# Splits, norms and gate rows around an RG-LRU, and the operands of the first modulation, in a hybrid Hyena / mLSTM / RG-LRU block

## The chip, the cores and the metric

The kernel runs on one core of a Trainium2 chip. The metric is device time in microseconds of one execution, lower is better. A core has TensorE (matmuls, shown as PE, and its weight loads, shown as PEld), VectorE (DVE), ScalarE (ACT), GpSimd (POOL) and SyncE (SP), which here only issues DMAs; each works through an instruction queue of its own, and semaphores join them.

## The reference

One layer of a backbone with model width D = 1024 for L = 2048 latent tokens and 256 context tokens, which run through the same input weights as a prefix and hand their final scan states on. Cut to what matters:

```python
mod   = (silu(c)     @ ada_w + ada_b).reshape(B, 1, 6, D)
mod_c = (silu(c_ctx) @ ada_w + ada_b).reshape(1, 1, 6, D)
hx = modulate(x,   norm1_g, mod,   0)     # rmsnorm(t, g) * (1 + m[i + 1]) + m[i]
hc = modulate(ctx, norm1_g, mod_c, 0)
z_ctx, z_lat = hc @ w_in, hx @ w_in       # one input projection for all groups
...
xr = dwconv(zx, rg_conv)                  # RG-LRU, 256 channels, both directions
r, i = sigmoid(gate blocks of xr)
log_a = -8 * r * softplus(-rg_lambda)
a, b = exp(log_a), sqrt(-expm1(2 * log_a)) * (i * xr)     # h[t] = a[t] * h[t-1] + b[t]
...
b = cumsum(log_f); g = b[-1] - b + log_i  # mLSTM, 4 heads of 128, chunks of 128 tokens
S = (q @ k.T) * exp(b_t - b_s + log_i_s - m_t)
...
x = x + mod[2] * (concat(head_rmsnorm of hyena, mlstm, rglru) @ w_out)
x = x + mod[5] * (square(relu(modulate(x, norm2_g, mod, 3) @ mlp_w1)) @ mlp_w2)
out = rmsnorm(x, final_g)
```

The Hyena group (256 channels) is a long convolution over the tokens in row-major order, with filters that a small network with two sine layers makes. The mLSTM reads the tokens in column-major order. Its gates (16 columns of the projection) give, per head and direction, rows over all 2304 tokens: running sums of the forget gates, running maxima, and exponentials of these.

## The kernel before

The program is written by hand, one instruction list per engine. The order of work is fixed by these five lists and by counting semaphores (`wait_ge`, `then_inc`); nothing is planned by a scheduler. The SBUF buffers are views into one array called `arena`, at addresses given in KB, and the eight PSUM banks are `pb`.

**The modulation and the filters, at the start.** TensorE's first work is the two sine layers of the filter network, four fp32 matmuls each, and, between them, four blocks of the first modulation (`ada_block`, L2090). A block multiplies silu(c) and silu(c_ctx), held as two columns per 128 rows (`cvec`), by 512 columns of `ada_w`, 8 matmuls deep. Its result is two rows of 512 in PSUM. ScalarE copies the four pairs of rows to `arow`, and sixteen transposes (`ada_columns`, L2115) turn them into columns. VectorE adds the bias and writes `modT` (L1513). From `modT` come the factors by which the tokens are modulated. The token loop follows: eight fp32 transposes per 128 tokens (L2145), with the filter network's last layer between them.

**Projections.** The columns of `w_in` are done in jobs of 128 columns, in the order of the list `JOBS`: around the change these are rgg0, rgx0, rgg1, o3, rgx1, gates, k0, v0, q0, k1, and the other heads'. A weight tile is split into two f16 parts, first by ScalarE (`split_hi`), then by VectorE (`split_lo`), and a 512-token block is 8 x 3 = 24 matmuls (`project`, L316; `project_chunks`, L325, with tokens as stationary operand). Blocks alternate between PSUM banks 0 and 1; block u waits until block u - 2 has been evicted (`p_ev`). A job has four blocks of latent tokens and one of the 256 context tokens.

**RG-LRU.** It runs in two parts j of 128 channels: convolution over four tokens on VectorE (L1563 to L1567, from the buffer `ZR`), gate matmuls (L2289), gate activations on ScalarE (L1059 to L1065), the scans on VectorE (L1688), a GELU product, and the norm over groups of channels, done in two halves of 1024 tokens. For each half ScalarE squares (L605), TensorE sums over channels with a matrix of ones (L622, two matmuls of 512 columns), ScalarE takes the root (L615), and VectorE scales (L630). Behind part 0 TensorE does two blocks of the next job, the two norm halves, and the other three blocks. Behind part 1 it is the same with k0, the keys of head 0.

**Gate rows of the mLSTM.** The rows lie as 64 partitions x 2304 columns, of which 16 carry data. VectorE makes sums and running maxima (L1706 to L1736), ScalarE takes four exponentials (L1114 to L1117), GpSimd splits one of the results into three bf16 terms over the full tile (L1405 to L1411), and SP copies two of these by eight DMAs into place (L727) for the heads. TensorE turns the others into columns (L2308 to L2321).

**The heads.** For each head: eviction of keys (`keys`, L1092), queries (L1153) and values by ScalarE, the key and query convolutions on VectorE (L1567), decays on ScalarE (L1180, L1200), the states on VectorE (L1800), and TensorE's chunk matmuls (L2349, L2366, L2400 to L2418). In the head loop ScalarE waits for the head's key convolution before it evicts the first query block:

```python
act.wait_ge(S("cv"), 12 + 3 * h + 1)
```

`block_sums` (L2190) is the rest of the modulation, done between other work: `ada_w` as 128 stationary columns, one column of silu(c) moving.

## Time and profile before

| | |
|---|---|
| device time, median of 3 runs | 2682.4 us (2680.49 to 2684.11) |
| the profiled execution | 2685.68 us; span of its instructions 2683.9 us |
| mean granted TensorE clock | 0.976 of full speed |
| PE busy | 2533.0 us, 94% of the span |
| PEld busy (beside PE) | 1387.4 us, 52% |
| DVE busy | 1680.4 us, 63% |
| ACT busy | 983.7 us, 37% |
| POOL busy | 421.0 us, 16% |
| chain that ended last | PE 81%, DVE 8%, ACT 4%, issue 4% |

The busy shares are averages over stages that have different limits. The chain is followed back from the last instruction, at each step to what released it or to the instruction before it on its engine, so its shares tell which engine set the time where. Timelines and chains below have one line for a run of like instructions: start, busy time, engine, line of the code, shape and count; in square brackets stands the idle time of the engine just before, and what ended it.

### The profile page before, as it was taken

Reading aid. Unit: us, or ns where it says so; the run is one execution under the profiler, and the core shown is the slowest. Engines: PE = TensorE matmul, PEld = TensorE weight load, DVE = VectorE, ACT = ScalarE, POOL = GpSimd, SP = SyncE. Lnnn points to the kernel's source line nnn. Section 1 sums busy time; section 2 is a strip of 40 time slices with the busy share of each in tenths; the row PEclk is TensorE's granted clock in tenths of the full one; section 3 lists DMA queues with packets and bytes.
Section 4 is the critical chain, followed back from the end, with each engine's and each line's share of the span. In section 5 each row is a group of like instructions: output and inputs, shape, how many; then the busy total and the mean of one; then the engine's idle time right before and its main releaser. Section 6 shows DMA issues by size and latency. Waiting matters only on the chain.

```text
span 2683.9 us, 37716 instructions
## 1 busy us (share of the span) xinstructions
PE 2533.0 (94%) x14972; PEld 1387.4 (52%) x14972; DVE 1680.4 (63%) x2894; ACT 983.7 (37%) x1886; POOL 421.0 (16%) x370
## 2 busy tenths in 40 slices
PE   7888989997998999989998999999999999999997
PEld 2444656643676868675544444444444444444443
DVE  6851545576977656556578778877866544454445
ACT  3844434457343424233445333423332222122112
POOL 0408446000100000021231110110110000000000
PEclk9999999998999999999999999999999999999999
DMA  7403322100000000040335343434337122212212
GB/s 228 135 19 129 98 91 82 22 22 7 25 20 10 17 18 18 34 111 17 95 102 184 109 146 118 145 111 143 124 123 269 50 80 87 87 44 87 87 59 63
DMA packets 145639, 229.11 MB, mean 85 GB/s; under 512 B 15128, under 2 KB 84248, under 8 KB 140856
## 3 DMA queue, kind: packets, MB, share of 16 engines
q1 hardware_dynamic: 140856, 209.93, 24.2%
q0 software_dynamic: 4608, 16.78, 2.0%
q8 instruction: 119, 1.95, 0.3%
q14 instruction: 56, 0.46, 0.1%
HBM read 163.60 MB, written 62.92 MB: 84 GB/s over the span
## 4 chain that ended last, share of the span: by engine, by line
PE 81%; DVE 8%; ACT 4%; issue 4%; DMA 1%; POOL 1%; SPq 0%; DVEq 0%; ACTq 0%; POOLq 0%
PE pb L2534 24%; PE pb L2471 22%; PE pb L316 12%; PE pb L325 5%; PE pb L2450 3%; PE pb L2400 2%; PE pb L2349 1%; DVE arena L1567 1%; PE pb L2289 1%; PE pb L2417 1%; PE pb L2418 1%; PE pb L295 1%; PE pb L2090 1%; PE pb L2366 1%; PE pb L2182 1%
## 5 line engine op out<-in xcount | busy, mean ns | idle before, releaser
L2534 PE MATMUL pb<-arena 128*128 128x512 f16 x3072 | 667.9, 379 | 0.0
L2471 PE MATMUL pb<-arena 128*128 128x512 f16 (+2 forms) x2760 | 590.2, 375 | 7.4 <-DVE arena L1922 4.1
L2534 PEld LDWEIGHTS pb<-arena 128*128 128x128 f16 x3072 | 300.5, 98 | 362.5
L2054 DVE SCALAR_TENSOR_TENSOR arena<-pb,arena 128x512 f32<-128x512 f32 x512 | 352.7, 691 | 184.8 <-PE pb L2534 184.1
L316 PE MATMUL pb<-arena 128*128 128x512 f16 (+1 forms) x1992 | 424.2, 374 | 16.6 <-ACT arena L1153 5.7
L2471 PEld LDWEIGHTS pb<-arena 128*128 128x128 f16 x2760 | 268.0, 98 | 324.6 <-issue 5.9
L316 PEld LDWEIGHTS pb<-arena 128*128 128x128 f16 x1992 | 196.2, 99 | 243.2 <-issue 21.4
L2029 DVE TENSOR_TENSOR arena<-arena,pb 128x512 f32<-128x512 f32 x224 | 149.4, 684 | 251.1 <-PE pb L2471 251.1
L1305 ACT ACTIVATE arena<-arena 128x512 f32<-128x512 f32 x256 | 160.6, 627 | 172.8 <-DVE arena L2029 168.7
L1305 ACT ACTIVATE arena<-pb 128x512 f32<-128x512 f32 x32 | 19.1, 596 | 511.7 <-PE pb L2471 510.9
L1922 DVE SCALAR_TENSOR_TENSOR arena<-arena 128x512 f16<-128x512 f32 (+1 forms) x144 | 170.6, 1203 | 11.7 <-ACT arena L1252 11.4
L325 PE MATMUL pb<-arena 128*128 128x128 f16 x2880 | 170.2, 219 | 1.9 <-ACT arena L1185 1.9
L325 PEld LDWEIGHTS pb<-arena 128*128 128x128 f16 x2880 | 165.5, 98 | 3.9 <-issue 2.5
L1437 POOL TENSOR_TENSOR arena<-arena 128x1024 f32<-128x1024 f32 x32 | 82.7, 2605 | 479.3 <-DMA arena<-in_mlp_w 479.3
L2450 PE MATMUL pb<-arena 128*128 128x512 f16 x528 | 117.6, 383 | 1.0 <-DVE arena L1863 1.0
L1471 POOL TENSOR_TENSOR rst<-ssq,mhalf 128x2 f32<-128x2 f32 x8 | 5.6, 699 | 690.9 <-DVE ssq L2036 690.9
L1252 ACT ACTIVATE arena<-arena 128x512 f16<-128x512 f32 x112 | 63.4, 622 | 136.5 <-DVE arena L1922 132.6
L1567 DVE SCALAR_TENSOR_TENSOR arena<-arena,cols 128x2048 f32<-128x2048 f32 (+1 forms) x53 | 101.2, 1909 | 1.9
L1427 POOL TENSOR_TENSOR MS<-MS,mhalf 128x1 f32<-128x1 f32 x64 | 37.0, 578 | 387.5 <-DVE MS L1858 387.5
L1180 ACT ACTIVATE arena<-pb,CC 128x128 f32<-128x128 f32 x136 | 48.2, 367 | 112.5 <-PE pb L2344 110.9
L2014 DVE TENSOR_TENSOR arena<-arena 128x512 f16<-128x512 f32 x128 | 87.5, 686 | 2.2 <-ACT arena L1322 2.2
L2450 PEld LDWEIGHTS pb<-arena 128*128 128x128 f16 x528 | 52.0, 99 | 62.3 <-issue 2.4
(320 smaller groups left out, 3203.2 us busy)
## 6 DMA issues: line engine op xcount, KB each, us to landing
w1x<-arena SPq DMA_DIRECT2D x16, 1792.0 KB, 8.8
arena<-w1x SPq DMA_DIRECT2D x16, 1792.0 KB, 9.3
arena<-in_x SPq DMA_DIRECT2D x128, 128.0 KB, 4.1
arena<-in_ada_rest POOLq DMA_DIRECT2D x32, 512.0 KB, 4.0
arena<-in_mlp_w SPq DMA_DIRECT2D x64, 256.0 KB, 3.8
arena<-in_mlp_w SPq DMA_DIRECT2D x16, 1024.0 KB, 6.3
w2x<-arena SPq DMA_DIRECT2D x16, 1024.0 KB, 8.4
arena<-w2x SPq DMA_DIRECT2D x16, 1024.0 KB, 4.9
```

What stands on the lines that cost most here:

```text
L316: mm = pe.matmul(pb[:, bank(jb, b), 0:n], whl[:, (i + 1) % 2, KT * ws + k, :], hT[:, k, hs, t0:t0 + n], start=(k == 0 and m == 0), stop=(k ...
L325: mm = pe.matmul(pb[:, 1 if chunk else bank(jb, b), P * q:P * q + P], lhs, whl[:, (i + 1) % 2, KT * ws + k, :], start=(k == 0 and m == 0), ...
L1305: act.activation(dst, src, func, scale=scale).then_inc(S("u_act"), 1)
L1437: pool.tensor_tensor(v[:, f], v[:, f], m5bc, ALU.mult).then_inc(S("g_add"), 1)
L1567: ins = dve.scalar_tensor_tensor(dst, zz[:, k:k + n], wc[:, k:k + 1], dst, ALU.mult, ALU.add)
L1922: dve.scalar_tensor_tensor(lo, src, WS, hi, ALU.mult, ALU.subtract).then_inc(S("g_lo"), 1)
L2014: dve.tensor_tensor(ACTP[s % 2][:, b, 1, :], CB4[b], ACTP[s % 2][:, b, 0, :], ALU.subtract).then_inc(S("s_lo"), 1)
L2029: dve.tensor_tensor(dst, src, bank(j), ALU.add).then_inc(S("u_c"), 1)
L2054: dve.scalar_tensor_tensor(xs, pb[:, 4 + n % 4, :], 1.0 / (WS * AS), xs, ALU.mult, ALU.add).then_inc(S("acc"), 1)
L2450: mm = pe.matmul(pb[:, 2 * (t % 2) + dh, :], yT[:, k, ys, c0:c0 + P], wop[:, k, ws, BLK * dh:BLK * dh + BLK], start=(k == 0 and m == 0), s ...
L2471: mm = pe.matmul(pb[:, up_bank(g, j), c], W1P[g % 2][WDEST[a]][0][:, ws, P * k:P * k + P], token_op(b, L // 2, c)[:, k, hs, :], start=(k = ...
L2534: mm = pe.matmul(pb[:, 4 + n % 4, :], ACTP[sl][:, 2 * f + th, hs, P * tt:P * tt + P], W2P[sl][:, f, ws, BLK * dh:BLK * dh + BLK], start=(f ...
```

## The change

In the first modulation the operands are exchanged: 128 columns of `ada_w` are the stationary operand, and the two columns of silu are moving. The result arises as columns, in the bank that VectorE reads. `ada_columns`, `arow` and ScalarE's four copies go.

In the RG-LRU's part 0, the split of the gates' weights and three blocks of the next job come ahead of the norm, two behind it. In part 1, two blocks of k0 are cut into quarters (`project_quarter`) and put between the gate matmuls; the other three stand around the norm, and both halves of the split stand ahead of it. The convolution's input `ZR` gets a second buffer for part 1, which then takes the keys of head 0.

In the gate rows two VectorE additions go. Two exponentials of 2304 columns become 18 each, of 128 columns, with the former addend as bias. The row that is split into three bf16 terms is packed by SP through memory (4 stores, 1 load) into 128 partitions x 288 columns; GpSimd splits it there, and SP brings the three terms into place (3 stores, 12 loads).

In head 1 ScalarE evicts the first query block without the wait for the key convolution, and the tanh of the keys, with its wait, moves from behind the first block's eviction to behind the second's.

```diff
@@ -297,6 +295,19 @@
+        def project_quarter(pe, jb, b, part):
+            i, u = jb["i"], unit(jb, b)
+            if part == 0:
+                pe.wait_ge(S("w_split"), i + 1)
+                pe.wait_ge(S("p_ev"), u - 1)
+            for k in (2 * part, 2 * part + 1):
+                for m, (ws, hs) in enumerate(((0, 0), (0, 1), (1, 0))):
+                    mm = pe.matmul(pb[:, u % 2, :], whl[:, (i + 1) % 2, KT * ws + k, :], hT[:, k, hs, BLK * b:BLK * b + BLK],
+                                   start=(k == 0 and m == 0), stop=(k == KT - 1 and m == 2))
+            if part == 3:
+                mm.then_inc(S("p_mm"), 1)
...
@@ -361,7 +372,8 @@
-        ZR = view(163.25, [LT])
+        ZR = [view(163.25, [LT]), view(200, [L + 8])]
+        K0_MM = {12: ((0, 0),), 14: ((0, 1),), 15: ((0, 2),), 16: ((0, 3), (1, 0), (1, 1), (1, 2)), 17: ((1, 3),)}
...
@@ -384,8 +396,9 @@
-        ROWM = view(106, [LT], BF16)
-        ROWL = view(110.5, [LT], BF16)
+        RPC = LT // 8
+        RP = view(179.5, [RPC])
+        RPT = [view(180.625 + 0.5625 * i, [RPC], BF16) for i in range(3)]
...
@@ -598,13 +611,12 @@
-        def half_norm_act(act, y, sq, rs, j, between):
+        def half_norm_act(act, y, sq, rs, j, behind):
-                if e:
-                    between()
+                behind[e]()
...
@@ -614,13 +626,12 @@
-        def half_norm_pe(pe, sq, j):
-            for e, c in enumerate(HALVES):
-                pe.wait_ge(S("nm_sq"), 2 + 2 * j + e + 1)
-                for x in range(2):
-                    b = c.start // BLK + x
-                    pe.matmul(pb[:, 4 + b, :], gones, sq[:, BLK * b:BLK * b + BLK], start=True, stop=True
-                              ).then_inc(S("nm_mm"), 1)
+        def half_norm_pe(pe, sq, j, e):
+            pe.wait_ge(S("nm_sq"), 2 + 2 * j + e + 1)
+            for x in range(2):
+                b = HALVES[e].start // BLK + x
+                pe.matmul(pb[:, 4 + b, :], gones, sq[:, BLK * b:BLK * b + BLK], start=True, stop=True
+                          ).then_inc(S("nm_mm"), 1)
...
@@ -721,10 +732,19 @@
-            for i, term in enumerate((ROWM, ROWL)):
-                sp.wait_ge(S("rs_term"), 3 + i)
+            sp.wait_ge(S("r_rows"), 3)
+            for g in range(4):
+                sp.dma_start(dr["r_flat"][4 * g:4 * g + 4, :], LN[32 * g:32 * g + 4, :]).then_inc(S("rs_in"), 16)
+            sp.wait_ge(S("rs_in"), 16 * 4)
+            sp.wait_ge(S("r_tr"), 4)
+            sp.dma_start(RP, dr["r_flat"].rearrange("r (c k) -> (r c) k", c=8)).then_inc(S("rs_in"), 16)
+            for i, term in enumerate(RPT):
+                sp.wait_ge(S("rs_term"), (2, 4, 5)[i])
+                sp.dma_start(dr["r_terms"][i].rearrange("r (c k) -> (r c) k", c=8), term).then_inc(S("rs_in"), 16)
+            sp.wait_ge(S("rs_in"), 16 * 8)
+            for i in range(3):
-                    sp.dma_start(ROWS[32 * g + 4 * (i + 1):32 * g + 4 * (i + 2), :], term[32 * g:32 * g + 4, :]
+                    sp.dma_start(ROWS[32 * g + 4 * i:32 * g + 4 * (i + 1), :], dr["r_terms"][i, 4 * g:4 * g + 4, :]
...
@@ -865,12 +885,8 @@
-            for b in range(4):
-                if b == 3:
-                    for t in range(2):
-                        token_square(t)
-                act.wait_ge(S("ada_mm"), b + 1)
-                act.activation(arow[0:2, b * BLK:(b + 1) * BLK], pb[0:2, ABK[b], :], ACT.Copy).then_inc(S("ada_ev"), 1)
+            for t in range(2):
+                token_square(t)
...
@@ -987,7 +1003,7 @@
-                    dst, src = ((to_rows(ZR[:, 1:1 + L], b), cr(pb[:, u % 2, :])) if b < NB else
+                    dst, src = ((to_rows(ZR[j][:, 1:1 + L], b), cr(pb[:, u % 2, :])) if b < NB else
...
@@ -996,7 +1012,7 @@
-                        dst, src = ZM[:, 1 + BLK * b:1 + BLK * b + BLK], pb[:, u % 2, :]
+                        dst, src = (ZM if h else ZR[1])[:, 1 + BLK * b:1 + BLK * b + BLK], pb[:, u % 2, :]
...
@@ -1050,6 +1066,8 @@
+                        if j and d and x == 1:
+                            keys(0, (0,))
...
@@ -1069,20 +1087,22 @@
-                if j == 1:
-                    split_hi(act, J["gates"]["i"] + 2)
-                following = (lambda b: x_in(1, b)) if j == 0 else (lambda b: keys(0, b))
-                half_norm_act(act, HS[0][:, 0:L], GG[j], OM[:, 0:L], j, lambda: following((0, 1)))
-                    x_in(1, range(2, NB + 1))
+                    x_in(1, (0, 1))
+                    half_norm_act(act, HS[0][:, 0:L], GG[0], OM[:, 0:L], 0, (lambda: x_in(1, (2,)), lambda: None))
+                    x_in(1, (3, 4))
+                else:
+                    keys(0, (1,))
+                    split_hi(act, J["gates"]["i"] + 2)
+                    keys(0, (2,))
+                    half_norm_act(act, HS[0][:, 0:L], GG[1], OM[:, 0:L], 1, (lambda: keys(0, (3,)), lambda: keys(0, (4,))))
-            keys(0, range(2, NB + 1))
...
@@ -1113,8 +1133,14 @@
-            act.activation(CW[64:128], RR[0:64], ACT.Exp).then_inc(S("r_rows"), 1)
-            act.activation(LN[0:64], LN[0:64], ACT.Exp).then_inc(S("r_rows"), 1)
+            for n in range(NTC):
+                c = slice(P * n, P * n + P)
+                ins = act.activation(CW[64:128, c], CW[0:64, c], ACT.Exp, bias=NL[0:64, n:n + 1])
+            ins.then_inc(S("r_rows"), 1)
+            for n in range(NTC):
+                c = slice(P * n, P * n + P)
+                ins = act.activation(LN[0:64, c], LN[64:128, c], ACT.Exp, bias=M0[64:128, n:n + 1])
+            ins.then_inc(S("r_rows"), 1)
...
@@ -1145,7 +1171,8 @@
-                act.wait_ge(S("cv"), 12 + 3 * h + 1)
+                if h != 1:
+                    act.wait_ge(S("cv"), 12 + 3 * h + 1)
...
@@ -1154,7 +1181,7 @@
-                    if b == 0:
+                    if b == (1 if h == 1 else 0):
...
@@ -1400,15 +1427,16 @@
-            pool.wait_ge(S("r_rows"), 3)
-            pool.tensor_copy(ROWS, LN).then_inc(S("rs_term"), 1)
-            pool.wait_ge(S("rs_term"), 1)
-            pool.tensor_tensor(LN, LN, ROWS, ALU.subtract).then_inc(S("rs_term"), 1)
+            pool.memset(ROWS, 0.0).then_inc(S("rs_term"), 1)
+            pool.wait_ge(S("rs_in"), 16 * 5)
+            pool.tensor_copy(RPT[0], RP).then_inc(S("rs_term"), 1)
-            pool.tensor_copy(ROWM, LN).then_inc(S("rs_term"), 1)
+            pool.tensor_tensor(RP, RP, RPT[0], ALU.subtract).then_inc(S("rs_term"), 1)
-            pool.tensor_tensor(ROWL, LN, ROWM, ALU.subtract).then_inc(S("rs_term"), 1)
+            pool.tensor_copy(RPT[1], RP).then_inc(S("rs_term"), 1)
+            pool.wait_ge(S("rs_term"), 4)
+            pool.tensor_tensor(RPT[2], RP, RPT[1], ALU.subtract).then_inc(S("rs_term"), 1)
...
@@ -1648,12 +1676,13 @@
-                split_lo(dve, J["gates" if j else "rgg1"]["i"])
+                if j == 0:
+                    split_lo(dve, J["rgg1"]["i"])
-                conv(XR[:, 0:L], 4, wc, ZR).then_inc(S("cv"), 1)
+                conv(XR[:, 0:L], 4, wc, ZR[j]).then_inc(S("cv"), 1)
...
@@ -1696,12 +1725,12 @@
+                split_lo(dve, J["gates"]["i"] + 2 * j)
-            split_lo(dve, J["gates"]["i"] + 2)
...
@@ -1729,11 +1758,7 @@
-            ch(dve.tensor_tensor(AR[0:64, :], M0[0:64, :], NL[0:64, :], ALU.add))
-            v = lambda a: a.rearrange("p (n t) -> p n t", t=P)
-            bc = lambda a: a.rearrange("p (n t) -> p n t", t=1).broadcast_to([64, NTC, P])
-            ch(dve.tensor_tensor(v(LN[0:64]), v(LN[64:128]), bc(M0[64:128, :]), ALU.add))
-            dve.tensor_tensor(v(RR[0:64]), v(CW[0:64]), bc(NL[0:64, :]), ALU.add).then_inc(S("r_m"), 1)
+            dve.tensor_tensor(AR[0:64, :], M0[0:64, :], NL[0:64, :], ALU.add).then_inc(S("r_m"), 1)
...
@@ -1755,7 +1780,7 @@
-                conv(KX[:, 0:L], 4, wc, ZK if h == 1 else ZM).then_inc(S("cv"), 1)
+                conv(KX[:, 0:L], 4, wc, (ZR[1], ZK, ZM, ZM)[h]).then_inc(S("cv"), 1)
...
@@ -2086,8 +2111,10 @@
-                for k in range(KT):
-                    mm = pe.matmul(pb[0:2, ABK[b], :], cvec[:, k, :], ada_in[b][:, k, :], start=(k == 0), stop=(k == KT - 1))
+                for i in range(4 * b, 4 * b + 4):
+                    for k in range(KT):
+                        mm = pe.matmul(pb[:, 1, 2 * i:2 * i + 2], ada_in[b][:, k, P * (i % 4):P * (i % 4) + P], cvec[:, k, :],
+                                       start=(k == 0), stop=(k == KT - 1))
...
@@ -2109,13 +2136,6 @@
-            def ada_columns():
-                pe.wait_ge(S("ada_ev"), 4)
-                for i in range(2 * KT):
-                    mm = pe.transpose(pb[:, 1, 2 * i:2 * i + 2], arow[0:2, P * i:P * i + P], ident[0:2, 0:2])
-                mm.then_inc(S("ada_mm"), 1)
...
@@ -2146,7 +2166,6 @@
-                    ada_columns()
...
@@ -2293,12 +2312,20 @@
+                    for b, part in K0_MM.get(v, ()):
+                        project_quarter(pe, J["k0"], b, part)
-                following = J["rgx1" if j == 0 else "k0"]
-                project(pe, following, (0, 1))
-                half_norm_pe(pe, GG[j], j)
-                project(pe, following, range(2, NB + 1))
+                if j == 0:
+                    project(pe, J["rgx1"], (0, 1, 2))
+                    half_norm_pe(pe, GG[0], 0, 0)
+                    half_norm_pe(pe, GG[0], 0, 1)
+                    project(pe, J["rgx1"], (3, 4))
+                else:
+                    project(pe, J["k0"], (2, 3))
+                    half_norm_pe(pe, GG[1], 1, 0)
+                    project(pe, J["k0"], (4,))
+                    half_norm_pe(pe, GG[1], 1, 1)
...
@@ -2355,8 +2382,7 @@
-                        pe.wait_ge(S("rs_in"), 16 * 8)
-                        pe.wait_ge(S("rs_term"), 4)
+                        pe.wait_ge(S("rs_in"), 16 * 20)
...
```

## Rows read from the trace of the kernel before

**Rows 1.** Chain of waits, 21 to 62 us: start us, us, what

```profile
23.45 7.45 PE pb L2090 x16
...
42.03 13.82 PE pb L2090 x32
...
55.86 1.02 PE pb L2145 x8
56.88 1.07 PE pb L2115 x16
...
60.29 0.11 DVE modT L1513
```

**Rows 2.** Chain of waits, 505 to 520 us: the longest run of block sums

```profile
509.32 2.57 PE pb L2190 x24
```

**Rows 3.** Windows: us, busy PE, PEld, DVE, ACT, POOL, then PEclk, DMA

```profile
511.30:512.00 0.70, 0.70 (x7) 0.70 (x7) 0.64 (x1) 0.00 (x0) 0.00 (x0) 1.00 0.11 23
513.00:514.00 1.00, 1.00 (x3) 0.48 (x2) 0.80 (x2) 0.79 (x2) 0.00 (x0) 0.50 0.00 0
279.00:280.20 1.20, 1.20 (x13) 1.20 (x13) 1.13 (x3) 0.64 (x1) 0.00 (x0) 1.00 0.00 0
282.00:283.00 1.00, 1.00 (x7) 1.00 (x7) 0.97 (x3) 0.00 (x0) 0.00 (x0) 0.50 0.00 0
```

**Rows 4.** L2417, an fp32 matmul: ns min/median/max in two stretches, and windows

```profile
L2417 PEld LDWEIGHTS pb<-arena x4: 332/335/338, 774.7 to 775.8; 128*128 128x128 f32 x4
...
L2417 PEld LDWEIGHTS pb<-arena x8: 192/192/192, 781.8 to 788.9; 128*128 128x128 f32 x8
...
774.00:776.00 2.00, 0.88 (x4) 1.01 (x4) 0.50 0.03 8
780.90:783.00 2.10, 0.77 (x4) 0.61 (x4) 1.00 0.00 0
```

**Rows 5.** Timeline of PE: start us, us, instruction, in brackets idle before it

```profile
572.31 3.78 PE L622 MATMUL pb<-arena,conv_consts 128*128 128x512 f32 x4 [3.07 <-ACT arena L605]
...
848.01 13.40 PE L316 MATMUL pb<-arena 128*128 128x512 f16 x48 [5.71 <-ACT arena L1153]
```

**Rows 6.** Chain of waits, 260 to 300 us: two projection blocks

```profile
267.32 10.36 PE pb L316 x48
```

**Rows 7.** Timeline of DVE, columns as in rows 5

```profile
590.25 0.06 DVE L1563 MEMSET arena<- 128x1 f32 x1 [1.18 <-ACT arena L992]
...
671.19 2.60 DVE L630 SCALAR_TENSOR_TENSOR arena<-arena,cols 128x1024 f32<-128x1024 f32 x2 [8.16 <-ACT arena L615]
...
680.85 2.55 DVE L1706 SCALAR_TENSOR_TENSOR arena<-arena 64x2304 f32<-64x2304 f32 x1
...
712.21 2.55 DVE L1735 TENSOR_TENSOR arena<-arena,M 64x2304 f32<-64x2304 f32 x1
...
729.26 11.67 DVE L1567 SCALAR_TENSOR_TENSOR arena<-arena,cols 128x256 f32<-128x256 f32 x3
...
847.90 1.52 DVE L1567 SCALAR_TENSOR_TENSOR arena<-arena,cols 128x256 f32<-128x256 f32 x3
...
862.11 0.06 DVE L1563 MEMSET arena<- 128x1 f32 x1 [7.79 <-ACT arena L1153]
```

**Rows 8.** Timeline of ACT, columns as in rows 5

```profile
614.22 0.47 ACT L1059 ACTIVATE arena<-pb,rbh 128x256 f32<-128x256 f32 x1 [0.60 <-PE pb L2289]
...
721.79 2.12 ACT L1117 ACTIVATE arena<-arena 64x2304 f32<-64x2304 f32 x1
...
758.70 0.63 ACT L1180 ACTIVATE arena<-pb,CC 128x128 f32<-128x128 f32 x2 [1.33 <-DVE arena L1785]
...
769.24 0.63 ACT L1200 ACTIVATE arena<-pb,CC 128x128 f32<-128x128 f32 x2 [1.19 <-PE pb L2366]
```

**Rows 9.** Timeline of SP, and DMA issues of 735 to 760 us

```profile
735.99 7.13 SPq L727 DMA_DIRECT2D arena<-arena  x8
...
arena<-in_gml SPq DMA_DIRECT2D x1, 64.0 KB, 2.9
```

More of the change, by code:

```diff
@@ L144, in program @@
         ada_in = [view(at, [KT, BLK]) for at in (24, 40, 56, 88)]
-        arow = view(104, [2 * D])
-        ABK = (1, 7, 0, 6)
         X1f = view(88, [HYW, FFT2])
@@ L420, in program @@
         MS = sb("MS", [P, 2, 4])
-        ZQ = view(200, [L])
+        ZQ = view(163.25, [L])
         QF = 0.25 * DH ** -0.5
@@ L1510, in modulation @@
             def modulation():
-                dve.wait_ge(S("ada_mm"), 5)
+                dve.wait_ge(S("ada_mm"), 4)
                 mb = col("adab", 0, 2 * KT).rearrange("p (a b) -> p a b", b=1)
@@ L1573, in mod_sums @@
                 r = slice(2 * SUMS[part].start, 2 * SUMS[part].stop)
-                dve.wait_ge(S("ada_mm"), 6 + part)
+                dve.wait_ge(S("ada_mm"), 5 + part)
                 dve.tensor_tensor(modR[:, r], pb[:, SUM_BANK[part], r], col("adab", 2 * KT + r.start, r.stop - r.start), ALU.add
@@ L2654 @@
     for name, shape, dt in (("b_rows", (P, 2 * KT, L // 2), F16), ("b_extra", (P, 3 * 4096), F16), ("o_park", (P, NB, BLK), F32),
+                            ("r_flat", (16, LT), F32), ("r_terms", (3, 16, LT), BF16),
                             ("w1x", (DFF // 256, P, 7, 2 * BLK), F16), ("w2x", (DFF // 256, P, 2, 2, D), F16)):
```

## Prediction

> **What bounds the kernel now.** I read the chain of waits first, from its start, because it shows which engine sets the time of each stretch. From 23 to 56 us TensorE is on it nearly without a break, with the four blocks of the first modulation (L2090) and the sine matmuls between them; then come eight token transposes, the sixteen small transposes of the modulation (L2115), and VectorE's sum at 60.29 [rows 1]. Between the RG-LRU and the first mLSTM head no engine holds the chain for long: the timelines of VectorE and ScalarE show it going from hand to hand through gates, norm, mLSTM rows and key convolution. Behind them the chain is TensorE's loops, one after the other, so what is won or lost ahead moves the end by as much. Last I read the granted clock by stretch, because the change makes TensorE's matmuls thin.
>
> **The exchanged operands.** Before, a block is 8 fp32 matmuls with 2 stationary columns and 512 moving ones; the trace shows an fp32 matmul as two records, 64 for four blocks, and 32 of them take 13.82 us, 0.43 each [rows 1]. After, a block is 32 matmuls with 128 stationary columns and 2 moving ones: 256 records. The nearest rows are the block sums, 24 records with 128 stationary columns and one moving: 2.57 us, 0.107 each [rows 2]. At that rate 256 take 27.4 us against 27.6, so nothing is won. The sixteen small transposes go (1.07 us), and ScalarE's four copies of the rows with them, of which the chain shows none.
>
> The clock decides. Both long runs of block sums begin at 2.4 GHz and end at 1.2 GHz, though TensorE and its weight loads are busy for 100% of the stretch: the granted clock reads 1.00 up to 512 and 0.50 from 513, and 1.00 up to 280.2 and 0.50 at 282 [rows 3]. The records follow one another there without a gap. So these thin matmuls did not hold the clock up, and the new blocks hold ten times as many. At 0.50 an fp32 weight load takes 335 ns, at 1.00 192 [rows 4]. A thin record is then priced between 0.107 us (the load hides its growth) and 0.25 (all 143 ns of it show); I take 0.213, half the rate, for the growth of the load is nearest to that. Beside this: the Trainium skill, "TensorE: Matmul & The Clock Gate", section "LDWEIGHTS (loading the stationary operand)", gives a load as its columns over 1.2 in ns, 107 for 128 columns, and does not tell the levels of the clock apart; by it 256 loads take 27.3 us at either. The block sums at full clock agree with it, the 335 ns do not.
>
> 256 x 0.213 = 54.6 us. The four sine matmuls of the second layer stand between the blocks; at the lower level two such matmuls take 3.78 us [rows 5], so 7.6 for four. VectorE's sine work fits beside the blocks. From 23.45 the blocks then end at 85.6. The sine matmuls can lift the clock for a while: each lift gives back what a run of block sums shows, 24 x 0.106 = 2.5 us, with none to three of them; I take two, 5 us: 80.6. Before, the blocks ended at 55.86, so 24.8 us are lost. From there to the modulation's sum it took 4.43 us, 3.4 without L2115; at half clock up to twice that; I take 5.6, another 1.2. **Front: 26.0 us lost**, bounds 20 and 31. The two token squares that ScalarE does earlier hide behind the blocks, and win nothing.
>
> **RG-LRU order.** Part 0: the weight split and three of five blocks of the next projection go ahead of the norm; its last two follow behind. VectorE's convolution had waited for the last of five evictions at 590.25 [rows 7]; now the norm ends last, an estimated 3.3 us earlier. TensorE has moved one block (24 matmuls at 10.36/48 [rows 6], 5.2 us) into its waits for the norm, so the gates projection ends 5.2 us earlier, 7.1 if the norm's matmuls also find the full clock (half of their 3.78 [rows 5]). The first gate activation moves from 614.22 [rows 8]: 5.7 won. In part 1, eight quarter blocks of the key projection (6 matmuls, 1.3 us each) go between the gate matmuls. TensorE waits there for ScalarE's gate activations, and four of the eight stand where ScalarE waits for the scan; I price them at zero. Without that cover each costs up to 1.3 us. The first key eviction hides in the same wait.
>
> The second norm: VectorE waited 8.16 us for ScalarE [rows 7]. The norm's two matmuls ran cold, 3.78 where full clock takes half [rows 5], 1.9; two key evictions stood in between, of which I put 0.4 on the chain: 2.3 won. The split that stood behind the norm, between 671.19 and 680.85 [rows 7], goes ahead of it into that wait: 0.9 won.
>
> **Packed rows.** Two VectorE adds of 2.55 ahead of ScalarE's exponentials go: 5.1 won [rows 7]. In return two Exp of 2304 columns, 2.12 each, become 36 of 128 columns with the addend as their bias. Two such Exp back to back take 0.63 and one some 0.36, so each more costs 0.27 [rows 8]: 9.7 against 4.2, 5.5 lost. Bounds: nothing (by columns alone) and 8.6 (0.36 each, no overlap); the pair is the nearest row. GpSimd's four passes shrink from 2304 columns to 288. Three VectorE instructions of 256 columns had taken 11.67 us beside them, which take 1.52 where GpSimd is idle [rows 7]. That stall ended at 758.70, where ScalarE waited 1.33 for VectorE [rows 8]. Next late is TensorE's run of k1, whose end lay little before: 2.3 won, between the 1.3 of the wait and, if TensorE too were early, the 10.2 of the stall. The new DMAs: 4 stores, 1 load, 3 stores and 12 loads on SP's queue; behind them stand only one gain row and the next head's weights. Eight took 7.13 us to issue and a small load 2.9 to land [rows 9]; 20 take 17.8, with four landings in series 29.4. From the end of the exponentials, some 715, that is 744, and the heads, at 769.24 before [rows 8], need the rows at about 758. Zero, with some 13 us to spare. **Sum: 5.7 + 2.3 + 0.9 + 5.1 - 5.5 + 2.3 = 10.8 won**, bounds 8 and 16.
>
> **Head 1.** ScalarE no longer waits for the key convolution before it evicts the first query block, so TensorE's wait of 5.71 at 848.01 goes [rows 5], and the cold run behind it: 13.40 for two blocks that take 10.36 at full clock [rows 6]. That is 8.7 at TensorE. VectorE's query convolution, which had waited 7.79 at 862.11 [rows 7], now starts behind VectorE's own key work, 7.8 earlier, and is what ends last. **7.8 won**, bounds 5.7 and 8.7.
>
> **Sum.** 26.0 - 10.8 - 7.8 = 7.4 us lost. The profiled execution took 2685.7 (span 2683.9 and 1.8 around it): 2693.1. It stands 3.3 above the median of 2682.4, so on the scale of medians 2689.8.
>
> **Rivals.** *The clock holds.* If the runs of block sums lost it for another reason, the blocks take 27.4 us and the front wins about 1.5: 2685.7 - 1.5 - 18.6 = 2665.6, 2662.3 by medians, faster by 0.75%. For it speaks that TensorE is never idle there; against it that both runs fell in the same way. It decides in the front alone: the gains outweigh the loss by 5.4 us once the upper level gives back 18 us of the 54.6 instead of 5. Chance 0.15. Behind it stands the Trainium skill, "TensorE: Matmul & The Clock Gate", section "What's actually happening": the gate follows how busy TensorE has been; read by the busy column it would stay open, and the two stretches so far disagree.
>
> *The small exponentials don't overlap.* They then cost 8.6 instead of 5.5, and TensorE, which waits for them, starts its next block cold, as at 848.01 (some 1.7 more): 12.2 lost in all, 2694.6 by medians. For it: their sources lie in SBUF and each has a bias column; against it the pair at 0.63. Chance 0.17.
>
> *The packed rows come late.* Each us beyond the 13 is paid by the heads in full; landings of 8 us instead of 2.9 take 20 more, so 7 are paid: 2697 by medians. For it: four landings in series; against it the 2.9. Chance 0.03.
>
> **How the numbers follow.** No difference means here less than 0.2%, 5.4 us, about what a measurement of this kernel can tell. The forecast has 0.65, with a range of its own from 2681 to 2698: the front's 20 to 31 against gains of 14 to 25, which will not all fall to one side. Of it 0.38 is slower, 0.26 within, 0.01 faster; the exponentials give 0.12 slower and 0.05 within; the late rows 0.03 slower; the held clock 0.15 faster. Together faster 0.16, same 0.31, slower 0.53. The range leaves out the held clock and little else: 2674 to 2699.
>
> **What would show it.** In the profile after, the blocks have 256 records at a granted clock near 0.5, and the modulation's sum comes at 84 to 90 us instead of 60.29. Measured from that sum, the first gate activation of part 1 lies 5 to 7 us earlier than before, the first key decay of head 0 8 to 16, that of head 1 some 18. I am wrong if the clock reads 1.00 for most of 27 to 50 us, if the 36 exponentials take much from 9.7 us, if TensorE waits for a DMA where head 0 begins, or if the key quarters hold up the gate activations.

## The result and the profile after

The changed kernel takes 2689.57 us (median of 11 runs) against 2682.98 for the kernel before (11 runs): a ratio of 1.0026, with a 95% interval from 1.0017 to 1.0035. One of the 11 runs before took 4425.39 us, and the ratio leaves it out as a slow one. The change is slower by some 7 us. The forecast was 2689.8 us, between 2674 and 2699. The profiled execution took 2690.09 us, its span 2688.3 against 2683.9, and the mean granted clock was 0.971 against 0.976.

The chain of waits of the changed kernel from 21 to 92 us (start, us, what) answers to [rows 1]:

```profile
23.70 13.45 PE pb L2116 x64
37.15 3.62 PE pb L2128 x4
40.77 13.44 PE pb L2116 x64
54.21 3.62 PE pb L2128 x4
57.84 27.10 PE pb L2116 x128
...
89.97 0.11 DVE modT L1541
```

The 256 records of the blocks take 54.0 us, 0.211 each, and the modulation's sum comes at 89.97 instead of 60.29. Windows (columns as in [rows 3]) just ahead of these blocks and in them, and the weight loads of the blocks (minimum, median and maximum in ns) say at which clock:

```profile
18.20:23.60 5.40, 2.06 (x5) 0.94 (x4) 5.02 (x10) 0.63 (x1) 0.00 (x0) 0.50 1.05 388
24.00:30.00 6.00, 6.00 (x30) 6.00 (x30) 5.62 (x10) 0.63 (x1) 0.00 (x0) 0.50 1.05 387
...
70.00:80.00 10.00, 10.00 (x49) 10.00 (x48) 0.00 (x0) 1.62 (x4) 0.00 (x0) 0.50 0.31 93
...
L2116 PEld LDWEIGHTS pb<-small,arena x104: 333/333/333, 57.8 to 79.8; 128*128 128x128 f32 x104
```

TensorE and its weight loads are busy for the whole of the two stretches in the blocks, and the granted clock reads 0.50: the lower level, 1.2 GHz. It read 0.50 already ahead of the first block, where TensorE was busy for 2.06 of 5.40 us. So the thin matmuls did not lose the upper level here; they never brought it back.

Around the gate rows the timelines of ScalarE, TensorE and VectorE answer to [rows 7] and [rows 8]:

```profile
727.87 0.22 ACT L1134 ACTIVATE AR<-AR 64x18 f32<-64x18 f32 x1 [4.38 <-DVE AR L1761]
...
730.12 5.37 ACT L1138 ACTIVATE arena<-arena,NL 64x128 f32<-64x128 f32 x18
735.52 5.31 ACT L1142 ACTIVATE arena<-arena,M 64x128 f32<-64x128 f32 x18
...
773.13 0.39 ACT L1132 ACTIVATE arena<-pb 128x256 f32<-128x256 f32 x1 [2.02 <-PE pb L327]
773.41 0.62 ACT L1207 ACTIVATE arena<-pb,CC 128x128 f32<-128x128 f32 x2
...
735.55 1.97 PE L2348 MATMUL pb<-ident,arena 128*128 128x128 f32 x8 [1.53 <-ACT arena L1138]
741.47 2.40 PE L2348 MATMUL pb<-ident,arena 128*128 128x128 f32 x10 [3.96 <-ACT EM L1152]
743.66 29.43 PE L327 MATMUL pb<-arena 128*128 128x512 f16 x144
...
738.18 1.52 DVE L1595 SCALAR_TENSOR_TENSOR arena<-arena,cols 128x256 f32<-128x256 f32 x3
...
752.66 2.63 DVE L1792 SCALAR_TENSOR_TENSOR arena<-arena 128x2048 f32<-128x2048 f32 x2 [12.74 <-ACT arena L1187]
...
735.00:745.00 10.00, 5.50 (x22) 4.21 (x23) 4.66 (x9) 7.92 (x30) 1.10 (x1) 0.50 0.10 13
```

VectorE's stall beside GpSimd is gone (1.52 instead of 11.67) and VectorE has time to spare, 12.74 us at 752.66. TensorE is what is late now: it waits 1.53 and 3.96 us for ScalarE, which is at the small exponentials, and then does 144 projection matmuls without a break up to the first decay of head 0 at 773.41. Around these waits, from 735 to 745 us, the granted clock reads 0.50 (last line).

To see where the time went and came back, I follow eight starts through the profiles: VectorE's modulation sum; the first gate activation of part 0 and of part 1; the second norm's scaling on VectorE; its first instruction of the gate rows; ScalarE's first exponential of the gate rows; the first decay of head 0, and of head 1. The table gives the start in the kernel before, and by how many us it is later (+) or earlier in the others. The kernels E1 to E11 are those of the next section.

| | sum | gates 0 | gates 1 | norm | rows | exp | head 0 | head 1 |
|---|---|---|---|---|---|---|---|---|
| before, at | 60.20 | 513.18 | 614.22 | 671.19 | 680.85 | 717.38 | 758.70 | 875.34 |
| changed kernel | +29.69 | +23.84 | +18.71 | +16.82 | +15.67 | +10.49 | +14.71 | +6.42 |
| E1 no exchange | +0.46 | +0.07 | -5.07 | -6.97 | -8.10 | -13.28 | -9.06 | -17.34 |
| E2 exchange alone | +22.86 | +22.26 | +22.76 | +22.72 | +22.74 | +22.73 | +22.71 | +20.44 |
| E3 64 moving columns | +6.23 | +5.05 | -0.38 | -1.97 | -3.13 | -8.30 | -4.46 | -14.93 |
| E4 16 moving columns | +23.02 | +23.49 | +18.20 | +16.69 | +15.54 | +10.36 | +14.23 | +3.77 |
| E5 head 1 alone | +0.92 | +1.16 | +1.53 | +1.49 | +1.50 | +1.50 | +1.48 | -8.12 |
| E6 gate rows alone | +1.56 | +2.06 | +2.56 | +2.54 | +2.57 | +0.28 | +2.71 | +0.33 |
| E7 RG-LRU alone | +0.67 | -0.91 | -7.74 | -9.36 | -10.51 | -10.51 | -10.55 | -11.94 |
| E8 late exponentials | +0.11 | +3.80 | -1.68 | -3.29 | -4.42 | -9.60 | -12.21 | -21.51 |
| E9 wide exponentials | +0.34 | +3.49 | -1.65 | -3.55 | -4.69 | -4.70 | -6.32 | -15.88 |
| E10 no gate rows | +2.30 | +2.56 | -4.26 | -6.16 | -7.31 | -7.32 | -7.35 | -16.71 |
| E11 as E8 | +0.81 | +2.35 | -3.40 | -5.14 | -6.29 | -11.47 | -14.09 | -23.39 |

A difference between two neighbouring columns is what a stage won or lost. From gates 1 to head 0 such differences agree within 0.4 us between kernels that have the same code there. The other stages scatter more. From the sum to gates 0, where the code is the same in all kernels, they run from -5.85 (changed kernel) to +3.69 (E8). From head 0 to head 1, E2, E6 and E7 have the old code and still read -2.27, -2.38 and -1.39 against this profile of the kernel before. Each profile is one execution.

### The profile page after: what moved, and what is told of

It reads as the page before. It is cut to its first block, busy times and chain, and to the rows that moved or that the text cites. A ratio compares the mean times of both kernels' runs of the same rounds, so it can differ in the third digit from the quotient of the medians.

```text
span 2688.3 us, 38111 instructions
## 1 busy us (share of the span) xinstructions
PE 2546.3 (95%) x15148; PEld 1433.5 (53%) x15148; DVE 1662.9 (62%) x2892; ACT 985.5 (37%) x1916; POOL 410.5 (15%) x371
## 3 DMA queue, kind: packets, MB, share of 16 engines
q8 instruction: 120, 1.97, 0.3%
## 4 chain that ended last, share of the span: by engine, by line
PE 78%; issue 8%; DVE 6%; ACT 4%; POOL 2%; DMA 1%; SPq 0%; DVEq 0%; POOLq 0%; ACTq 0%
PE pb L2560 24%; PE pb L2497 22%; PE pb L327 12%; PE pb L2476 3%; PE pb L336 3%; PE pb L2116 2%; PE pb L2426 2%; PE pb L293 1%; POOL MS L1455 1%; PE pb L2376 1%; PE pb L2308 1%; PE pb L2201 1%; POOL arena L1446 1%; PE pb L2263 1%; PE pb L2202 1%
## 5 line engine op out<-in xcount | busy, mean ns | idle before, releaser
L327 PE MATMUL pb<-arena 128*128 128x512 f16 (+1 forms) x1944 | 410.7, 373 | 13.1 <-DVE arena L1576 4.5
L1595 DVE SCALAR_TENSOR_TENSOR arena<-arena,cols 128x2048 f32<-128x2048 f32 (+1 forms) x53 | 91.0, 1717 | 1.9
```

What stands on the lines that cost most here:

```text
L327: mm = pe.matmul(pb[:, bank(jb, b), 0:n], whl[:, (i + 1) % 2, KT * ws + k, :], hT[:, k, hs, t0:t0 + n], start=(k == 0 and m == 0), stop=(k ...
L1595: ins = dve.scalar_tensor_tensor(dst, zz[:, k:k + n], wc[:, k:k + 1], dst, ALU.mult, ALU.add)
```

## The experiments

**E1 and E2: the exchange taken out, and the exchange alone.** E1 is the changed kernel with the old blocks, `ada_columns` and ScalarE's copies; E2 is the kernel before with the exchange and nothing else; of its edit, the blocks:

```diff
-                for k in range(KT):
-                    mm = pe.matmul(pb[0:2, ABK[b], :], cvec[:, k, :], ada_in[b][:, k, :], start=(k == 0), stop=(k == KT - 1))
+                for i in range(4 * b, 4 * b + 4):
+                    for k in range(KT):
+                        mm = pe.matmul(pb[:, 1, 2 * i:2 * i + 2], ada_in[b][:, k, P * (i % 4):P * (i % 4) + P], cvec[:, k, :],
+                                       start=(k == 0), stop=(k == KT - 1))
```

E1 was expected as follows.

> The changed kernel with the operands of the first modulation as before (blocks of 2 stationary and 512 moving columns, ScalarE's four copies, the sixteen small transposes). My theory: the exchange alone loses the time, and the rest wins 18 to 20 us. The profiles of before and after put VectorE's modulation sum 29.7 us apart, the work behind the Hyena part 24.1 and the span 4.4; so this kernel should take some 2689.6 - 24 = 2665.5 us, 0.65% faster than before. Rival, the loss at the front is hidden: the late modulation is caught up again in the token loop, and the other parts are worth little; then it takes 2680 to 2690. Rival, part of the win belongs to the exchange (fewer copies on ScalarE): then it lies between, 2670 to 2675.

E1 took 2666.77 us (5 runs), a ratio of 0.9946 to before, 0.9932 to 0.9959.

> The kernel before with the exchanged operands alone. My theory: the blocks take 54 us at a granted clock of 0.50, the modulation's sum comes at about 90 instead of 60.29, and 24 us reach the end: 2683 + 24 = 2707 us, slower by 0.9%. Rival, hidden loss: within 5 us of before. Rival, the blocks were slow in the changed kernel for another reason (its other SBUF addresses or the two token squares): the sum then comes near 60 here.

E2 took 2707.61 us (4 runs), 1.0092 (1.0077 to 1.0107): 24.7 us slower than before. Taking the exchange out of the changed kernel gives back 22.8 us (2689.57 - 2666.77), putting it alone into the kernel before costs about the same, and E2's row of the table stays at +22.7 from the sum to head 0. So the exchange is the whole loss, and in E2 the stages up to head 0 hide none of it. (The times of E2 spread over 8.5 us, and its profile is of the fastest of its four runs, so the 24.7 are known to some 4 us either way.)

**E3 and E4: more moving columns.** Both are the changed kernel with the two columns of silu repeated, 32 times in E3 and 8 times in E4. The two wanted columns come out the same. The edit of E3:

```diff
-                        mm = pe.matmul(pb[:, 1, 2 * i:2 * i + 2], ada_in[b][:, k, P * (i % 4):P * (i % 4) + P], cvec[:, k, :],
-                                       start=(k == 0), stop=(k == KT - 1))
+                        mm = pe.matmul(pb[:, 1, 2 * i:2 * i + 64].rearrange("p (a r) -> p a r", r=2), ada_in[b][:, k, P * (i % 4):P * (i % 4) + P],
+                                       cvec[:, k:k + 1, :].broadcast_to([P, 32, 2]), start=(k == 0), stop=(k == KT - 1))
```

> The changed kernel with each of the 256 thin matmuls of the modulation given 64 moving columns instead of 2: the two columns repeated 32 times, so the wanted two columns come out the same and the next tile's matmuls overwrite the rest. My theory: it is the lower level of the clock that doubles the time of the blocks, and their matmuls left it there because they were thin. 64 moving columns at full clock cost an estimated 0.43 x 64 / 512 = 0.054 us a record, less than the 0.107 of a record that is set by the weight load; so if the granted clock reads 1.00 in the blocks, they take 27 to 35 us, the modulation's sum comes at 62 to 70, and the kernel takes 2664 to 2672 us. Rival, the weight load of 128 fp32 columns sets 0.21 us whatever the clock (while 387 GB/s of DMA land beside it, say): the granted clock may rise, the blocks stay at 54 us, and the time at 2690. Rival, the clock stays at 0.50 for such matmuls too: 54 us or more, 2690 to 2697.

E3 took 2670.92 us (5 runs), 0.9955 (0.9943 to 0.9968). Of E3 the chain of waits, two windows and the weight loads of two stretches:

```profile
23.63 13.55 PE pb L2116 x64
...
40.19 7.09 PE pb L2116 x64
...
49.06 14.24 PE pb L2116 x128
...
42.00:44.00 2.00, 2.00 (x21) 2.00 (x20) 1.82 (x4) 0.56 (x1) 0.00 (x0) 1.00 1.02 216
50.00:55.00 5.00, 5.00 (x48) 5.00 (x46) 4.69 (x8) 0.63 (x1) 0.00 (x0) 1.00 0.04 13
...
L2116 PEld LDWEIGHTS pb<-small,arena x63: 333/333/337, 23.4 to 36.7; 128*128 128x128 f32 x63
...
L2116 PEld LDWEIGHTS pb<-small,arena x64: 192/192/192, 49.9 to 56.9; 128*128 128x128 f32 x64
```

The reader is to see one and the same instruction at two prices. The first block still has loads of 333 ns and 0.212 us a record; the three others have loads of 192 ns and 0.111 us a record, though each of their matmuls moves 32 times as many columns as in the changed kernel. The blocks take 34.9 us instead of 54.0. So it is the clock that doubled the time, and not the weight load as such. Nor is it the DMA beside it: the changed kernel's last block is as slow (0.212) beside 93 GB/s as its first (0.210) beside 387, and E3's second block is fast beside 216. For E3's first block the level is told by its loads, which take 333 ns as they do at 0.50 elsewhere; the trace has no record of the granted clock before 39.5 us.

> As the run with 64 moving columns, with 16 instead (the two columns repeated 8 times). At either clock 16 columns cost less than the weight load, so the time of the blocks is that of the clock alone: 27 us if the granted clock reads 1.00, 54 us if it reads 0.50, between for a mixture. By my theory the clock is at least as low as with 64 columns; a time near 2689.6 is the likeliest, 2666 the other case. If the weight load alone sets the time, 54 us whatever the clock.

E4 took 2691.18 us (11 runs), 1.0029 (1.0020 to 1.0038), like the changed kernel. Of its chain of waits:

```profile
23.73 13.47 PE pb L2116 x64
37.19 3.60 PE pb L2128 x4
40.79 10.37 PE pb L2116 x64
51.16 3.60 PE pb L2128 x4
54.76 24.01 PE pb L2116 x128
```

Twice the sine matmuls (L2128) are followed by a block that is some 3.1 us shorter than 13.45 or 27.10; in E4 the granted clock reads 0.84 from 40 to 45 us and 0.50 from 45 to 50. These are lifts of the clock that the blocks then lost again. E2 has the same two. The same 128 stationary columns thus have both prices within one block, with the clock on record at both. The changed kernel's profile has no lift; in E3 the clock reads 1.00 from its first record at 39.5 us to the end of the blocks.

**E5, E6 and E7: the other three parts, each alone in the kernel before.** E5 is the two edits of ScalarE's list for head 1:

```diff
-                act.wait_ge(S("cv"), 12 + 3 * h + 1)
+                if h != 1:
+                    act.wait_ge(S("cv"), 12 + 3 * h + 1)
...
-                    if b == 0:
+                    if b == (1 if h == 1 else 0):
```

> The kernel before with ScalarE's new order in head 1 alone. My theory: TensorE's wait of 5.71 us and the cold run behind it go, and with the order unchanged ahead of it 7.8 us are won (bounds 5.7 and 8.7): some 2675 us. The traces of before and after, with all parts in, show 9.2 us won between head 0's first decay and head 1. Rival: without the earlier start of the gate rows the key convolution of head 1 ends last, VectorE stays where it was, and under 3 us are won.

E5 took 2674.77 us (7 runs), 0.9968 (0.9956 to 0.9980): 8.6 us won. From head 0 to head 1 its profile has -9.60 (from +1.48 to -8.12), against -1.4 to -2.4 in the three kernels with the old code there.

E6 has the small exponentials, no VectorE additions, and the packed row:

```diff
-            act.activation(CW[64:128], RR[0:64], ACT.Exp).then_inc(S("r_rows"), 1)
-            act.activation(LN[0:64], LN[0:64], ACT.Exp).then_inc(S("r_rows"), 1)
+            for n in range(NTC):
+                c = slice(P * n, P * n + P)
+                ins = act.activation(CW[64:128, c], CW[0:64, c], ACT.Exp, bias=NL[0:64, n:n + 1])
+            ins.then_inc(S("r_rows"), 1)
...
```

> The kernel before with the changed gate rows alone (two VectorE additions out, 36 small exponentials with a bias, the packed row). My theory: 5.1 us won on VectorE, some 6 lost on ScalarE, the stall of VectorE beside GpSimd gone, which frees about 2 us ahead of head 0; together 1 to 2 us won, within 0.2% of before. Rival: the small exponentials cost more than they win, 2 to 6 us slower. Rival: the stall of 11.67 us was on the path in full, and 8 us or more are won.

E6 took 2685.63 us (11 runs), 1.0009 (1.0000 to 1.0018). From rows to head 0 the profile has +0.14 (from +2.57 to +2.71): no win at all. VectorE was ready 5.1 us earlier, but ScalarE began its exponentials only 2.3 us earlier against the kernel's own later start (+0.28 against +2.57), since ahead of them it had waited no longer than that for VectorE; and they take 10.67 us instead of 4.24. The 1 to 2 us that were expected did not come.

E7 has `project_quarter`, the new places of the splits, and the second buffer of `ZR`:

```diff
-                following = J["rgx1" if j == 0 else "k0"]
-                project(pe, following, (0, 1))
-                half_norm_pe(pe, GG[j], j)
-                project(pe, following, range(2, NB + 1))
+                if j == 0:
+                    project(pe, J["rgx1"], (0, 1, 2))
+                    half_norm_pe(pe, GG[0], 0, 0)
+                    half_norm_pe(pe, GG[0], 0, 1)
+                    project(pe, J["rgx1"], (3, 4))
...
```

> The kernel before with the RG-LRU's order alone (splits ahead of the norms, blocks of the next job ahead of the norm or between the gate matmuls, the second input buffer). My theory: 5.7 us won ahead of part 0's gates and 3.2 around the norm of part 1, 8.9 in all: some 2674 us. Rival: the eight quarters of the key projection hold up the gate matmuls, each by up to 1.3 us, and the win falls to 4 or less. Rival: what part 1 wins is lost again at the gate rows, which wait for ScalarE's later projections; 5 to 6 us won.

E7 took 2674.33 us (7 runs), 0.9972 (0.9962 to 0.9983): 7.5 us won by the ratio, 9.0 by the medians (2683.32 - 2674.33). Its profile has -6.83 from gates 0 to gates 1 and -2.77 from there to rows; what part 1 wins stays won up to head 0. The quarters of the key projection don't hold up the gate activations: in part 1 the first ones of the two directions lie 17.7 us apart in E7, as in the kernel before.

**E8 and E11: the second set of exponentials later.** E8 is E1 with this moved on ScalarE's list; E11 is the same kernel, measured again beside E9 and E10:

```diff
-            for n in range(NTC):
-                c = slice(P * n, P * n + P)
-                ins = act.activation(LN[0:64, c], LN[64:128, c], ACT.Exp, bias=M0[64:128, n:n + 1])
-            ins.then_inc(S("r_rows"), 1)
             raw_queries(1)
...
             raw_queries(2)
+            for n in range(NTC):
+                c = slice(P * n, P * n + P)
+                ins = act.activation(LN[0:64, c], LN[64:128, c], ACT.Exp, bias=M0[64:128, n:n + 1])
+            ins.then_inc(S("r_rows"), 1)
             raw_queries(3)
```

> The changed kernel with the first modulation's operands as before, and with the second set of 18 exponentials (5.3 us, for the packed row) moved behind the eviction of the third query block, where ScalarE had waited 5.2 us for TensorE. My theory: in the changed kernel TensorE waits 3.96 us for ScalarE's evictions behind these exponentials, and head 0 begins when TensorE's run of keys ends; so 4 to 5 us are won against the run without the exchange: some 2662 us, the first decay of head 0 4 to 5 us earlier. Rival: the packed row's transfers, which now begin later, come after head 0 needs them; then TensorE waits for a DMA there and less is won. Rival: the run of keys doesn't set the start of head 0, and nothing is won.

E8 took 2656.65 us (4 runs), 0.9909 (0.9895 to 0.9923). Timelines of its ScalarE and TensorE, and a window:

```profile
710.04 5.37 ACT L1144 ACTIVATE arena<-arena,NL 64x128 f32<-64x128 f32 x18
...
718.40 5.31 ACT L1160 ACTIVATE arena<-arena,M 64x128 f32<-64x128 f32 x18
...
746.49 0.62 ACT L1213 ACTIVATE arena<-pb,CC 128x128 f32<-128x128 f32 x2
...
715.47 2.18 PE L2360 MATMUL pb<-ident,arena 128*128 128x128 f32 x18 [0.31 <-ACT arena L1144]
717.49 28.68 PE L329 MATMUL pb<-arena 128*128 128x512 f16 x144
...
712.00:718.00 6.00, 5.69 (x56) 5.27 (x56) 5.81 (x6) 5.41 (x22) 2.02 (x1) 1.00 0.01 4
```

TensorE's two waits of 1.53 and 3.96 us have become one of 0.31, and from exp to head 0 the profile takes 38.71 us instead of 45.54: 6.8 won. The late exponentials lie wholly in ScalarE's wait for TensorE. More than the 4 to 5 expected was won because with the wait the lower clock goes too: the granted clock reads 1.00 from 712 to 718, the 18 transposes (L2360) take 2.18 us, where in the changed kernel they took 1.97 and 2.40 with the wait of 3.96 between, and the 144 matmuls 28.68 instead of 29.43. The transfers of the packed row begin later and no TensorE wait for them shows at head 0.

> The kernel with the late exponentials once more, on the same chip as the two others, so that the three ways to make the gate rows can be held against each other and the earlier 2656.65 us, from four runs, gets an interval. My theory: 2657 to 2660 us, 7 us faster than the run without the exchange; by the two profiles the stretch from the first of these exponentials to the first decay of head 0 was 38.7 us against 45.5. Rival: the 2656.65 was a lucky set; then 2662, as first expected.

E11 took 2661.26 us (4 runs), 0.9917 (0.9904 to 0.9931), with the same 38.70 us. That is above the 2657 to 2660 expected and near the rival's 2662, so E8's 2656.65 may in part be luck. The two intervals overlap; between them this kernel is 0.83% to 0.91% faster than before, and of all that were run it is the fastest.

**E9 and E10: wide exponentials, and no gate rows.** E9 is E1 with the two wide exponentials and VectorE's two additions back, but with the packed row. E10 is the kernel before with the edits of E5 and E7 together.

> The changed kernel with the first modulation's operands as before, and with the two wide exponentials (2.12 us each) and the two VectorE additions in place of the 36 small exponentials; the packed row stays. It prices the small exponentials. My theory: they cost 6.4 us on ScalarE (10.68 against 4.24) and hold TensorE's transposes and run of keys up by that, against 5.1 on VectorE; so this kernel is 1 to 3 us faster than the run without the exchange and some 4 slower than the one with the late exponentials: about 2662 to 2665 us. Rival: VectorE's 5.1 us are on the path and ScalarE's are not; then it is 4 to 5 us slower than without the exchange, 2671 us.

E9 took 2663.42 us (5 runs), 0.9926 (0.9913 to 0.9938).

> The kernel before with the RG-LRU's order and head 1's, without the gate rows and without the exchange: what the gate rows are worth beside the other parts. The parts alone gave 7.5 (order) and 8.6 us (head 1). My theory: the parts add up and the gate rows as made are worth 0 to 2 us; so some 2683 - 16 = 2667 us, within 3 us of the run without the exchange. Rival: the gate rows' win of 5.1 us on VectorE counts only beside the new order (alone, ScalarE was the later one); then this kernel is 3 to 6 us slower than the run without the exchange, 2670 to 2673.

E10 took 2665.96 us (5 runs), 0.9936 (0.9922 to 0.9949): within its uncertainty the same as E1. From rows to head 0 the profiles take 77.81 us in E10, 76.89 in E1 and in the changed kernel, 76.22 in E9 and 70.05 in E11. The gate rows as made win 0.9 us. The packed row alone wins 1.6. Small exponentials instead of VectorE's additions lose 0.7, until the second set is moved; then they win 6.2. These are readings of one stage in one execution each. The times of the whole kernel give the same order of E11, E9 and E10, but by medians E11 is only 2.2 us ahead of E9 (2661.26 against 2663.42), and their intervals overlap; E9's profile is of its slowest run, 2666.60. So the 6.2 hold for the stage, and what of it reaches the end is not settled.

## Why the prediction came out, step by step

The forecast, 2689.8, came within 0.3 us of the median, and every term had the right direction. Its terms did less well than their sum, and that the sum came so close is luck.

**The front.** Right in mechanism: thin matmuls left TensorE at the lower level of the clock, and E3 and E4 show that the clock is the cause. One reading behind it was loose: the two runs of block sums do not end at 1.2 GHz. In both the granted clock reads 1.00 up to their end, and falls 0.6 and 0.2 us behind it (at 512.5 and 280.4). 256 records at 0.211 us (forecast 0.213) take 54.0 us. The step that was mis-sized is the lifts by the sine matmuls: two of 2.5 us each were taken off. The changed kernel's profile has none, so its sum came at 89.97 and not at 86.3 (60.29 + 26.0); E2 and E4 have two of 3.1 us, and their sums lie 22.9 and 23.0 us late. From the end of the blocks to the sum these two take 4.5 us, where 5.6 were forecast. What reaches part 0's gates is 22 to 24 us in all three, where 26.0 were forecast. In the changed kernel 5.9 us are given back between the sum and part 0, in a stage that scatters by several us between kernels with the same code. Part of it may be the clock in the token loop, in two windows of the changed kernel:

```profile
100.00:120.00 20.00, 15.92 (x90) 9.12 (x91) 17.59 (x39) 18.41 (x43) 11.14 (x14) 1.00 0.30 84
120.00:140.00 20.00, 16.94 (x95) 9.24 (x92) 18.44 (x41) 18.82 (x45) 11.65 (x15) 1.00 0.74 182
```

The granted clock reads 1.00 here, where the kernel before has 0.91 in both and E4 has 0.91 and 0.92. Why the clock stayed up there in this execution is not settled. The Trainium skill, "TensorE: Matmul & The Clock Gate", section "What's actually happening", has the gate follow how busy TensorE has been. By the busy column it should have opened in the blocks; with 100% busy it read 0.50, so the trace doesn't agree with the rule in that reading. The same page, section "LDWEIGHTS (loading the stationary operand)", gives a formula by which 128 columns take 107 ns. The 0.111 us from one record to the next in E3 are near it, the 0.211 at the lower level are not; the single load takes 192 and 333 ns in the trace, so the agreement is one of the pace and not of the load.

**RG-LRU order.** Forecast 5.7 and 3.2 us; in the changed kernel 5.13 (gates 0 to gates 1) and 3.04 (gates 1 to rows), in E7 6.83 and 2.77. Pricing the quarters at zero was right. The norm's wait on VectorE fell from 8.16 to 5.19 us:

```profile
688.01 2.60 DVE L641 SCALAR_TENSOR_TENSOR arena<-arena,cols 128x1024 f32<-128x1024 f32 x2 [5.19 <-ACT arena L627]
```

**Gate rows.** VectorE's 5.1 us were won (5.18 from rows to exp). The 36 exponentials take 10.68 us against 9.7 forecast, 0.30 each: the overlap of [rows 8] was there, a little weaker, so the rival without overlap (0.36 each) fell. Against the 4.24 before, they lose 6.4 where 5.5 were forecast. But a part of that rival's mechanism came true, and the forecast had it at nothing: TensorE waits for ScalarE behind them, and goes on at the lower clock. The whole term was 1.9 us won by forecast (5.1 - 5.5 + 2.3), and 0.96 by the trace. That TensorE's run of k1 is next late was right. The packed row's transfers hold nothing up.

**Head 1.** Forecast 7.8; 8.29 in the changed kernel, 8.6 by the runs of E5. TensorE's wait of 5.71 us ahead of the query projection is 0.78 now, and the three blocks behind it take 15.70 us, some 10.5 for two, where two took 13.40:

```profile
851.45 15.70 PE L327 MATMUL pb<-arena 128*128 128x512 f16 x72 [0.78 <-DVE arena L1888]
```

Of the 8.29, some 2 us may be scatter of the kernel before's profile, as E2, E6 and E7 show with the old code in this stage.

**The signs to look for.** Measured from the modulation's sum, head 0 comes 15.0 us earlier (forecast 8 to 16), but part 1's first gates 11.0 (forecast 5 to 7) and head 1 23.3 (some 18): both are off by about the 5.9 us given back in between. The sum forecast +7.4, on the profile as on the medians. At head 1 it is +6.4, on the span +4.4, and on the medians of 11 runs each +6.6.

The errors partly cancel: 2.2 us too much loss at the front (26.0 against 23.8), against 0.7 too much win in the RG-LRU's order, 0.9 too much in the gate rows and 0.5 too little in head 1. That leaves about 1.0, the difference of +7.4 and +6.4. The held clock, the rival on the other side, has its nearest run in E3, with 64 moving columns: 2670.92 us against its 2662.3, faster than before as it says, but with the first block still slow and 128x64 matmuls in place of 128x2.

## What to carry to other kernels

Before exchanging operands so that the short side moves, look in the trace at what the granted clock does in a run of such thin matmuls; here it halved the speed at 100% busy, and a repeated moving operand (E3) gave most of it back. When many small instructions replace a few wide ones on one engine, ask which of them somebody waits for and put the others into that engine's next wait: the same 36 exponentials lost 0.7 us of their stage in one place and won 6.2 in another, and the other engine's wait took its clock down as well. Time parts of a change alone: 16 us of win (E1 against before, by medians) were hidden here behind 23 us of loss.

## What the runs showed of the hardware that was not expected

In E3's first block the column of the granted clock reads 1.00 while the weight loads take 333 ns, the time they take at 0.50 elsewhere. The trace's records of the clock begin only at 39.5 us there, and the column shows 1.00 where it has none; the duration of the loads tells the level. The mean granted clock of such a run (0.985 in E3) is too high for the same reason. The lifts of the clock behind the sine matmuls differ between the profiles (none, two, or one that stays), which may be behind the spread of the changed kernel's runs, 2685.66 to 2694.78 us; this was not tried. One VectorE instruction of 256 columns, the first product of the context's key convolution, took 1.92 us beside GpSimd's passes of 2304 columns (L1565 at 727.30 in the kernel before) and 0.35 beside none (L1593 at 737.79 in the changed kernel).
